# Third norm's factor moved behind the router's product and the turning of the tokens

## What was changed

The norm's factor (one number for each token) no longer goes onto xnT ahead of the router and the turning. The router's weights are multiplied by the norm weights once; the router's product takes the unscaled hT, with four groups of 32 output partitions that each hold two of the eight channel tiles, and a product with a constant folding matrix (fold32) adds the four groups and puts tokens on the partitions. Four of the eight products stand between the sixth and the seventh "mo" product. ScalarE writes hT times the norm weight (h_gain) for each tile behind its square, and these are turned. The sums of squares are taken with tokens on the output's partitions, so that root and reciprocal are 1 column for each group of tokens. The factor is applied by VectorE in the operation that adds the router's bias, and by ScalarE in the copies from PSUM after the turning. The transposes run by column half first, and the last prefetched weight part waits for the sums of squares instead of for the transposes.

```diff
@@ -114,6 +114,7 @@
     c["bases"] = np.tile(np.repeat(np.arange(1, MAX_J) * SLOTS, NE), (P, 1))
     c["item_no"] = (p - (NE - 1))[:, None]
     c["first_items"] = np.where(p < NE, p, 0)[:, None]
+    c["fold32"] = (p[:, None] % 32 == np.arange(NE)[None, :])
     c["part32"] = np.tile((p % 32)[:, None], (1, SLOTS))
     dg = np.zeros((P, TS, TS))
     dg[:, np.arange(TS), np.arange(TS)] = 1
@@ -129,7 +130,7 @@
     "causal": ["causal0", "causal1"],
     "rows": ["score_rows"],
     "spread": ["spread_rows"],
-    "late": ["iota64", "before", "experts", "bases", "item_no", "first_items", "part32"],
+    "late": ["iota64", "before", "experts", "bases", "item_no", "first_items", "part32", "fold32"],
 }
 
 
@@ -184,10 +185,10 @@
     js += [("smT",)]
     js += [("mpv", h) for h in range(MH)]
     js += [("smv", 0), ("smv", 1), ("omt", 0), ("omt", 1)]
-    js += [("mo", m) for m in range(KD)]
+    js += [("mo", 0), ("mo", 1), ("rq",)] + [("mo", m) for m in range(2, KD)]
     js += [("ss", 3)]
     js += [("rl",)]
-    js += [("xr", r, g) for r in range(3) for g in range(2)]
+    js += [("xr", r, g) for g in range(2) for r in range(3)]
     js += [("pos",)]
     return js
 
@@ -366,6 +367,7 @@
         overc = at(temp_off + 608, (MAX_J - 1) * NE)
         overm = at(temp_off + 736, (MAX_J - 1) * NE)
         diag = at(temp_off + 864, P)
+        rq_s = temp[:, 2, :]
         diag_e = at(temp_off + 992, LIST)
 
         pw_off = top[0]
@@ -384,6 +386,9 @@
         posb = misc(3)
 
         xdiag = at(temp_off, 3, P)
+
+        h_gain = [at(qT_off + k * NT, NT) for k in range(KD - 1)] + [temp[:, 3, :]]
+        std_t, rstd_t = stat[:, 24:27], stat[:, 28:31]
 
         def weights(use):
 
@@ -564,9 +569,7 @@
             load_part(7, 1)
             wait_filled(sp, "mo", 7)
             load_part(8, 1)
-            for r in range(3):
-                for g in range(2):
-                    wait_filled(sp, "xr", r, g)
+            wait_filled(sp, "ss", 3)
             load_part(9, 1)
 
             sp.wait_ge(S("list_ready"), 3)
@@ -1093,28 +1096,51 @@
             for s in range(2):
                 wait_drained(pe, "omt", s)
             pe.wait_ge(S("w_mo_in"), 16)
+            def route(k):
+
+                wait_drained(pe, "mo", k)
+                return pe.matmul(rq[32 * (k % 4):32 * (k % 4) + 32, 0:NT], rw_sb[:, k, :], hT[:, k, :],
+                                 start=(k < 4), stop=(k >= 4), skip_group_check=True)
+
             for m in range(KD):
                 b = take(pe, "mo", m)
                 for h in range(MH):
                     ins = pe.matmul(b[:, 0:NT], w_mo_sb[:, h, m * P:(m + 1) * P], omT[:, h, :],
                                     start=(h == 0), stop=(h == MH - 1))
                 done(ins, "mo", m)
-            sum_squares(3)
+                if m == 1:
+                    rq = take(pe, "rq")
+                    pe.wait_ge(S("router_in"), 32)
+                if m == 5:
+                    for k in range(4):
+                        route(k)
+            for k in range(4, KD):
+                ins = route(k)
+            done(ins, "rq")
+            b = take(pe, "ss", 3)
+            pe.wait_ge(S("squares_added"), 2 * (KD - 2))
+            for r in range(3):
+                pe.matmul(b[0:ROWS[r], r:r + 1], xnT[:, 0, r * P:r * P + ROWS[r]], ones[:, 0:1],
+                          start=(r == 0), stop=False, skip_group_check=True)
+            pe.wait_ge(S("squares"), 2 * KD)
+            for r in range(3):
+                ins = pe.matmul(b[0:ROWS[r], r:r + 1], xnT[:, KD - 1, r * P:r * P + ROWS[r]], ones[:, 0:1],
+                                start=False, stop=True, skip_group_check=True)
+            done(ins, "ss", 3)
             b = take(pe, "rl")
-            pe.wait_ge(S("router_in"), 32)
+            pe.wait_ge(S("late_tables_in"), 16)
+            wait_drained(pe, "rq")
             for r in range(3):
-                for k in range(KD):
-                    if r == 0:
-                        pe.wait_ge(S("xn_ready"), 2 * KD + k + 1)
-                    ins = pe.matmul(b[0:ROWS[r], r * NE:(r + 1) * NE], xnT[:, k, r * P:r * P + ROWS[r]], rw_sb[:, k, :],
-                                    start=(k == 0), stop=(k == KD - 1))
+                ins = pe.matmul(b[0:ROWS[r], r * NE:(r + 1) * NE], rq_s[:, r * P:r * P + ROWS[r]], const("fold32"),
+                                start=True, stop=True)
             done(ins, "rl")
-            for r in range(3):
-                for g in range(2):
+            for g in range(2):
+                pe.wait_ge(S("xn_ready"), 2 * KD + 4 * g + 4)
+                for r in range(3):
                     b = take(pe, "xr", r, g)
                     for i in range(4):
                         k = 4 * g + i
-                        ins = pe.transpose(b[0:ROWS[r], i * P:(i + 1) * P], xnT[:, k, r * P:r * P + ROWS[r]], ident)
+                        ins = pe.transpose(b[0:ROWS[r], i * P:(i + 1) * P], h_gain[k][:, r * P:r * P + ROWS[r]], ident)
                     done(ins, "xr", r, g)
 
             b = take(pe, "pos")
@@ -1371,6 +1397,9 @@
                 for m in range(KD):
                     wait_drained(act, tag, m)
                     act.activation(xnT[:, m, :], hT[:, m, :], ACT.Square).then_inc(S("squares"), 1)
+                    if n == 3:
+                        act.activation(h_gain[m], hT[:, m, :], ACT.Copy, scale=gains[:, 16 + m:17 + m]
+                                       ).then_inc(S("xn_ready"), 1)
 
             def root(n):
                 b = result(act, "ss", n)
@@ -1584,13 +1613,20 @@
                 b = result(act, "smv", s)
                 copy(os_[:, s, :], b[:, :], "smv", s)
             squares(3, "mo")
-            root(3)
-            for r in range(3):
+            b = result(act, "ss", 3)
+            act.activation(std_t[:, 0:2], b[:, 0:2], ACT.Sqrt, bias=stat[:, 61:62], scale=1.0 / D)
+            act.activation(std_t[0:TS, 2:3], b[0:TS, 2:3], ACT.Sqrt, bias=stat[0:TS, 61:62], scale=1.0 / D
+                           ).then_inc(drained("ss", 3), 1)
+            wait_filled(act, "xr", 2, 0)
+            act.wait_ge(S("rstd_ready"), 2)
+            for r, g in ((0, 0), (0, 1), (2, 0), (2, 1), (1, 0), (1, 1)):
                 w = ROWS[r]
-                for g in range(2):
-                    b = result(act, "xr", r, g)
-                    out = xn01[:, r, g * 512:(g + 1) * 512] if r < 2 else etab[0:TS, g * 512:(g + 1) * 512]
-                    copy(out.rearrange("p (c q) -> p c q", c=4), b[0:w, :].rearrange("p (q c) -> p c q", c=4), "xr", r, g)
+                b = result(act, "xr", r, g)
+                if (r, g) == (1, 0):
+                    wait_filled(act, "xr", 2, 1)
+                out = xn01[:, r, g * 512:(g + 1) * 512] if r < 2 else etab[0:TS, g * 512:(g + 1) * 512]
+                act.activation(out.rearrange("p (c q) -> p c q", c=4), b[0:w, :].rearrange("p (q c) -> p c q", c=4),
+                               ACT.Copy, scale=rstd_t[0:w, r:r + 1]).then_inc(drained("xr", r, g), 1)
 
             def copy_tokens(nth):
                 act.wait_ge(S("xe_full"), nth)
@@ -1995,11 +2031,18 @@
                     v = b[:, h * P:(h + 1) * P].rearrange("p (b j) -> p b j", b=4)
                     ins = dve.tensor_copy(omT[:, h, TP + 4 * s:TP + 4 * s + 4], v[:, :, h])
                 ins.then_inc(drained("omt", s), 1)
+            dve.wait_ge(S("router_in"), 32)
+            dve.tensor_tensor(rw_sb, rw_sb, gains[:, 16:24].unsqueeze(2).to_broadcast([P, KD, NE]), ALU.mult
+                              ).then_inc(S("dve_step"), step())
             for m in range(KD):
                 add_product(3, "mo", m)
-            for m in range(KD):
-                wait_drained(dve, "mo", m)
-            norm(3, 16)
+            b = result(dve, "rq")
+            dve.tensor_copy(rq_s, b[:, 0:NT]).then_inc(drained("rq"), 1)
+            wait_drained(dve, "ss", 3)
+            dve.reciprocal(rstd_t[:, 0:2], std_t[:, 0:2]).then_inc(S("dve_step"), step())
+            dve.reciprocal(rstd_t[0:TS, 2:3], std_t[0:TS, 2:3]).then_inc(S("rstd_ready"), 1)
+            dve.wait_ge(S("dve_step"), steps[0])
+            dve.wait_ge(S("rstd_ready"), 2)
 
             three = at(small_off + 8, 3, 8)
             negmax, cnt3, need3 = stat[:, 0:3], stat[:, 4:7], stat[:, 8:11]
@@ -2009,9 +2052,13 @@
             dve.memset(gated, 0.0).then_inc(S("dve_step"), step())
             dve.wait_ge(S("dve_step"), steps[0])
             b = result(dve, "rl")
-            dve.tensor_tensor(lgr[0:TS, 2, :], b[0:TS, 2 * NE:3 * NE], rb_sb[0:TS, :], ALU.add).then_inc(S("dve_step"), step())
-            dve.tensor_tensor(lgr[:, 0:2, :], b[:, 0:2 * NE].rearrange("p (r e) -> p r e", r=2),
-                              rb_sb.unsqueeze(1).to_broadcast([P, 2, NE]), ALU.add).then_inc(drained("rl"), 1)
+            for r in (2, 0, 1):
+                w = ROWS[r]
```

(5 more changed lines are left out.)

## The program it belongs to

```
def rms_norm(x, g):
    y = x * lax.rsqrt(jnp.mean(x * x, axis=-1, keepdims=True) + EPS)
    return y * g

tok = concatenate([rms_norm(h_p, norm_ffn), rms_norm(h_s, norm_ffn)])   # 264 x 1024
logits = tok @ router_w + router_b                                      # 264 x 32
vals, idx = lax.top_k(logits, 4)
gates = jax.nn.softmax(vals, axis=-1)
# every expert e: act = clamped SwiGLU(tok @ w_up[e] + b_up[e]);  acc += c_e * (act @ w_down[e] + b_down[e])
```

## The kernel as it stood

| | before |
|---|---|
| time, median of 3 runs | 1264.84 us (1263.46 to 1270.69) |
| time of the profiled execution | 1261.45 us |
| span of the profiled execution | 1259.6 us |
| TensorE (products) busy | 1173.7 us, 93% |
| VectorE busy | 391.0 us, 31% |
| ScalarE busy | 224.9 us, 18% |
| moved by DMA | 452.07 MB, mean 359 GB/s |
| chain that ended last | TensorE 62%, DMA 21%, VectorE 13%, ScalarE 2% |

### Profiler output for the unedited kernel

One profiled execution on the slowest core, in us unless ns is written; L12 is line 12 of the kernel. 1 busy time (PEld: TensorE's weight loads), 2 busy tenths in 40 slices (PEclk: granted clock), 3 DMA queues, 4 the chain that ended last, 5 costly groups with the idle time before them and its releaser, 6 DMA issues.

```text
span 1259.6 us, 15464 instructions
## 1 busy us (share of the span) xinstructions
PE 1173.7 (93%) x6078; PEld 528.7 (42%) x6079; DVE 391.0 (31%) x908; ACT 224.9 (18%) x444; POOL 53.0 (4%) x68
## 2 busy tenths in 40 slices
PE   7997688988899999999999999999999998999997
PEld 5774556776433333333333333333323232333342
DVE  2376970243422232222323222222213121222212
ACT  1245551142211101011111101011111111010112
POOL 2127100000000000000000000000000000000000
PEclk9998799998899999999999999999999999999999
DMA  9234256279599999999999999999999999999993
GB/s 373 87 134 175 94 191 219 76 299 429 201 399 427 428 428 426 427 429 427 430 425 430 426 430 425 428 427 427 427 428 426 428 427 428 428 427 430 424 430 139
DMA packets 44216, 452.07 MB, mean 359 GB/s; under 512 B 5485, under 2 KB 6409, under 8 KB 18024
## 3 DMA queue, kind: packets, MB, share of 16 engines
q1 hardware_dynamic: 41663, 437.06, 82.9%
q0 software_dynamic: 2480, 14.02, 2.9%
HBM read 448.68 MB, written 2.61 MB: 358 GB/s over the span
## 4 chain that ended last, share of the span: by engine, by line
PE 62%; DMA 21%; DVE 13%; ACT 2%; issue 2%; POOL 0%; SPq 0%; DVEq 0%; ACTq 0%
PE psum L1200 20%; DMA mem<-in_w_up_dram 20%; PE psum L1237 15%; PE psum L701 4%; PE psum L1187 3%; PE psum L998 2%; DVE mem L2131 2%; PE psum L1154 2%; PE psum L906 2%; DVE mem L1897 2%; DVE mem L2123 1%; DVE mem L2126 1%; PE psum L1178 1%; ACT mem L1627 1%; DVE mem L2128 1%
## 5 line engine op out<-in xcount | busy, mean ns | idle before, releaser
L1200 PE MATMUL psum<-mem 128*64 128x512 f32 x2048 | 455.7, 595 | 15.6 <-DMA mem<-in_w_up_dram 13.5
L1200 PEld LDWEIGHTS psum<-mem 128*64 128x64 f32 x2048 | 142.5, 137 | 304.0 <-issue 275.3
L1237 PE MATMUL psum<-mem 128*64 128x512 f32 x1024 | 236.9, 600 | 0.0
L1237 PEld LDWEIGHTS psum<-mem 128*64 128x64 f32 x1024 | 66.6, 136 | 133.2 <-issue 112.6
L2123 DVE TENSOR_SCALAR mem<-psum 128x512 f32<-128x512 f32 x32 | 22.1, 692 | 280.5 <-PE psum L1200 280.5
L1627 ACT ACTIVATE mem<-mem 128x512 f32<-128x512 f32 x32 | 20.1, 629 | 471.6 <-DVE mem L2123 471.6
L1364 ACT ACTIVATE mem<-psum 128x512 f32<-128x512 f32 (+5 forms) x137 | 68.0, 546 | 141.4 <-PE psum L701 43.5
L2118 DVE TENSOR_TENSOR mem<-mem,psum 128x528 f32<-128x528 f32 x64 | 45.1, 704 | 131.8 <-PE psum L1187 131.8
L2108 DVE TENSOR_SCALAR mem<-mem 128x64 f32<-128x64 f32 x102 | 25.6, 310 | 128.8 <-PE psum L1172 99.4
L1187 PE MATMUL psum<-mem 128*128 128x264 f32 x256 | 65.5, 398 | 0.0
L1146 PE MATMUL psum<-mem 128*64 128x512 f32 x256 | 61.8, 604 | 1.4 <-DVE mem L2046 1.4
(11 more groups left out here) (327 smaller groups left out, 915.5 us busy)
## 6 DMA issues: line engine op xcount, KB each, us to landing
mem<-in_w_up_dram SPq DMA_DIRECT2D x128, 2048.0 KB, 32.9
mem<-in_w_down_dram SPq DMA_DIRECT2D x64, 2048.0 KB, 34.7
mem<-in_w_in_dram SPq DMA_DIRECT2D x8, 868.0 KB, 14.6
mem<-in_w_o_dram SPq DMA_DIRECT2D x1, 4096.0 KB, 14.2
mem<-in_cache_mem_k_dram SPq DMA_DIRECT2D x1, 4096.0 KB, 14.9
mem<-in_cache_mem_v_dram SPq DMA_DIRECT2D x1, 4096.0 KB, 21.3
mem<-in_w_mk_dram SPq DMA_DIRECT2D x1, 2048.0 KB, 8.2
mem<-in_w_mv_dram SPq DMA_DIRECT2D x1, 2048.0 KB, 14.3
```

Source lines behind the costliest of these rows:

```text
L1200: ins = pe.matmul(ps[64 * o:64 * o + 64, :], lhs, w[:, k % 2, g * 1024 + o * 512:g * 1024 + (o + 1) * 512], start=False, stop=(k == 7), sk ...
L1237: ins = pe.matmul(pso[64 * o:64 * o + 64, :], lhs, w[:, k % 4, o * 512:(o + 1) * 512], start=(k == 0), stop=(k == 7), skip_group_check=True)
```

## Measured

The kernel needs nearly the same time, 0.43% less.

The changed kernel takes 1258.9 us (median of 14 runs, 1254.0 to 1262.23) against 1264.38 us before (median of 14 runs, 1260.83 to 1270.69). The ratio is 0.9957 with a 95% interval of 0.9943 to 0.9971: faster by 5.5 us, 0.43%. The prediction was 1254.8 us.

What follows compares the result with a forecast made beforehand. The prediction took a chain through TensorE and VectorE to bound the kernel where the change acts. Counting 10.7 us earlier, less 0.7 us for a sparser start, gave 10 us and 1254.8 us, range 1251.0 to 1260.0.

Steps and rivals of the forecast that it cites:

- The likeliest case: Whole kernel: faster, chance 0.83, against 0.12 for within 0.5% and 0.05 for slower.
- The removal of the long chain: Last addition to h until logits: wide reciprocal, scaling and most router products leave; 13.5 us becomes 3.3 us.
- The six small sums: Between last addition and logits: copy and fold overlap these sums, together 1.0 us of the 3.3 us.
- The 48 router products of the prediction: Old chain before the turning: 48 router products taking 7.96 us at half clock.
- The turning sets the counting: Before the counting: turns at old pace end near 309.5 instead of 320.2 us, after the masks near 308.7.
- The forecast of 10.7 us: Up to the counting of the tokens' places: its start comes 10.7 us earlier, set by the turns.
- I take off 0.7 us for the sparser start: Allowance of 0.7 us taken off the gain for a sparser start, leaving 10 us, 0.8%.
- The rival way to a slower time: First 25 us of loop work: TensorE stays at half clock, costing up to 25 us, giving 1280 us; slower had 0.05.
- the likeliest sum: Whole kernel: counting 10.7 us earlier, less 0.7 us, gives 10 us gained and 1254.8 us.
- What the loop starts earlier reaches the end whole: Experts' loop: an earlier start should reach the end whole, since weight buffers are full and DMA waits for TensorE.

## Afterwards

### Why the prediction was right in direction and about twice too large

The prediction said 1254.8 us, 10 us or 0.8% faster, in a range of 1251.0 to 1260.0. Measured were 1258.9 us, 5.5 us or 0.43% faster (ratio 0.9957, 0.9943 to 0.9971). The direction and the range held. The likeliest case, a gain above 0.5%, is not what the median shows; it fell within 0.5%, which had a chance of 0.12, though the interval reaches 0.57%. That the range held is owed to its width: the loss behind the counting was seven times what the forecast allowed for it.

**The main cause.** The change makes the chain from the cross-attention's first output product to the counting of the tokens' places 9.6 us shorter (22.9 us instead of 32.5). Of this, 4.9 us are given back before the loop over the experts is under way, that is up to its first spreading of rows (the products that carry an expert's results back to the tokens), because TensorE then runs at 1.2 GHz where it had mostly been at 2.4. What is left, 4.7 and 4.9 us in two pairs of traces, goes unchanged to the end, and agrees with the 5.5 us of the medians within their interval of 3.7 to 7.2 us (0.0029 and 0.0057 of 1264.38).

**The removal of the long chain: right, 1 us too short.** The prediction replaced the 13.5 us from the last addition to the logits by 3.3 us. The trace shows 4.3 us (306.19 to 310.48). The six small sums took 1.3 us instead of 1.0, with the copy under them and the folding product behind them; and a clearing of a buffer on VectorE (0.39 us and the waits around it, 0.6 us in all), which had lain under the router's product before, now stands in the chain. The output products with the first four router products among them took 0.8 us longer up to the last addition (15.37 instead of 14.58 us), which the prediction had put at nothing. The 48 router products of the prediction are 24: each product in 32-bit floats has two records in the trace. Their 7.96 us stand.

**"The turning sets the counting": wrong, at no cost.** It was to keep its old pace of 4.77 us. It ran at full clock in 2.84 us, and the masks set the counting, 1.6 us after it. The forecast of 10.7 us up to that point was 9.6 in the trace. Of the 5.3 us by which the forecast of 10 us exceeds the 4.7 us of the traces, 1.1 arose up to here.

**"I take off 0.7 us for the sparser start": the step that failed.** This allowance for what is lost between the counting and the loop measured 4.9 us, which makes the other 4.2 us:

| stretch | before, us | after, us | lost |
|---|---|---|---|
| counting to the loop's first product | 11.36 | 13.46 | 2.10 |
| loop's first products, to the first spreading | 3.65 | 6.47 | 2.82 |

The granted clock was 0.50 from 316 to 325 us and 0.51 from 325 to 333 us in the changed kernel; before, it was 1.00 from 327 us on. That the clock is the cause, and not the new operations, is shown by the changed kernel with products that nobody reads put into two waits of TensorE: there the clock was full from 313 us on, the first gather took 1.87 us instead of 3.68, and the loop's first products 3.65 us instead of 6.47, on the same data and buffers. From the counting to the first spreading it took 14.97 us, the added products among them, against 19.93 us without them and 15.01 us in the kernel before. And in the old kernel with 6 such products ahead of the router's product and 3 behind the counting, the clock was at half in the loop's first products and they took 6.64 us, with none of the new operations. No wait for DMA is named in this stretch in the changed kernel's trace, and the DMA was as busy during the fast gather as during the slow one (share 0.97 in both), so the earlier prefetch is not the cause either.

**The rival way to a slower time.** The prediction named a half clock in the first part of the loop, but only as an extreme of 25 us, and left it out of the likeliest sum. The clock did not stay at half from the router's product on: it was full up to about 316 us and fell then. It was at half for the first 5.7 us of the loop (327.19 to about 332.9), which cost 2.8 us.

**"What the loop starts earlier reaches the end whole": right.** From the loop's first spreading of rows to the end, eight traces (the two kernels twice each, and four kernels with products that nobody reads put into TensorE's waits), with that start anywhere between 40.2 and 49.8 us behind the first output product, took 924.2 to 924.7 us.

**Where the old time had gone.** The old router product of 7.96 us looked like 8 us of work. In the old kernel with 19 products put into TensorE's waits it took 4.08 us at full clock. So a good part of the 9.6 us is the clock's and not the shorter work's. An estimate: that old kernel started the counting 30.2 us behind the first output product, with 5.8 us of added products in a wait of 3.1 us; without the surplus of 2.7 us it would be 27.5 us, 4.6 us later than the changed kernel's 22.9. By this, shorter work alone is worth about what was left of the gain, and the rest was full clock that was paid for behind the counting. Both kernels spend the same time at half clock in this part: adding up the stretches of 1 us from 284 to 344 us, each counted by how far its clock had gone from full to half, gives 17.1 us before and 17.1 us after, in both traces of each. The change did not remove these 17 us; it moved them from work that it shortened to work that it cannot shorten. They are no fixed price of this stretch: with products put into the waits they fell to 3.4 us (13 products) and 6.8 us (6) in the changed kernel and to 3.4 us (19) in the old one, and stayed at 17.1 us in the old one with 9.

**What stays open.** Less time at half clock did not show as a faster kernel. With 6 products put into the waits of the changed kernel the first spreading came 2.7 us sooner in the trace, and with 13 of them 1.9 us sooner; in the old kernel it came 0.5 us sooner with 19 and 2 us later with 9. In none of the four did the median differ from that of the unfilled kernel beyond the intervals. What makes the clock fall where it does is not shown, and no order of this stretch that keeps it full throughout was found.

### What to carry to other kernels

Before a stretch of short products is shortened, read the clock that was granted in it: where it is at half, part of its time is the clock's (here 7.96 us at half and 4.08 at full for one product), and the half-clock time can reappear in the work behind it. A forecast then needs the following work at both clocks (here 3.65 or 6.47 us for the loop's first products), not a small lump for it. Where the work ahead of a stretch varies from run to run, measure from a landmark behind that variation: spans that differed by 1.5 us hid a difference of 4.7 us.

### What the runs showed of the hardware that was not expected

The clock can fall while TensorE's rows show hardly any idle time. In the changed kernel with 13 products put into the waits behind the turning, TensorE was busy 3.98 of 4.00 us from 304 to 308 us, ahead of those products, with the router's products and the sums of one column, and the clock was then 0.50 from 309 to 312 us. In the changed kernel without them it was as busy from 304 to 308 us (3.98 of 4.00), and the clock stayed full to about 315.8 us. In the old kernel with 6 products put into the wait ahead of the router's product and 3 behind the counting it fell inside the router's products of 32 columns.

The clock can fall at different places in the same work. Up to the end of the turning the changed kernel does the same with and without the added products. Without them, in two traces, the clock fell 25.0 and 25.1 us behind the first output product, and the turning took 2.84 us. With 13 and with 6 of them it fell 18.3 and 18.5 us behind it, and the turning took 4.32 and 4.43 us. Whether the execution or something else in the program makes this difference is not shown. The Trainium skill, "TensorE: Matmul & The Clock Gate", section "Part 1: The HAM clock gate (the "warmup" mystery)", says that a monitor sets the clock by how busy the engine has been recently, and that the point at which it changes varies from run to run for one kernel. By little, two traces of the kernel before agree with the second part: there the clock fell 18.1 and 18.5 us behind the first output product.

Four router products of 32 output partitions each cost little more than one wide product: their eight records took 0.58 us in the chain at 301.74 us, while an output product of two records took 0.45 us (14.49 us for 32). The Trainium skill, "TensorEngine Tiling (Array Packing)", section "When to Use Tiling", lists fourfold column tiling for a stationary side 32 wide; the trace agrees, with 0.58 us for four.
